# GpSimd sums of a softmax's exponentials, and wider VectorE instructions, in a decoder step

### What does this kernel compute?

```python
def fox_attention(q, k, v, f_q, f_k, qpos, kpos):            # forgetting attention
    ...
        s = jnp.einsum('bqhd,bkhd->bhqk', qb, k) * scale
        s = s + (jnp.swapaxes(fqb, 1, 2)[..., :, None] - fk_t[..., None, :])
        p = jax.nn.softmax(jnp.where(mask, s, -jnp.inf), axis=-1)
        return jnp.einsum('bhqk,bkhd->bqhd', p, v)

def stick_breaking_attention(q, k, v, qpos, kpos):
    ...
        z = jnp.einsum('bqhd,bkhd->bhqk', qb, k) * scale
        log_fail = jnp.where(mask, jax.nn.log_sigmoid(-z), 0.0)
        tail = lax.cumsum(log_fail, axis=3, reverse=True) - log_fail
        w = jnp.where(mask, jnp.exp(jax.nn.log_sigmoid(z) + tail), 0.0)
        return jnp.einsum('bhqk,bkhd->bqhd', w, v)
```

### What does the change do?

For the first five "f" heads GpSimd adds the eight tiles of exponentials by halves (8 to 4 to 2 to 1), and one matmul of ones with the remaining tile, issued ahead of the next "s" head's values, gives the sum over the keys. The sixth "f" head keeps its eight matmuls of ones, which now all write the same half of the columns. The division of a pair of heads moves: for the first two pairs it stands ahead of a later "s" head's output, and its reciprocal reads PSUM. The output of an "f" head is 130 columns wide instead of 260. The maximum over the eight tiles, one reduction before, becomes four element-wise maxima; the sums of later tiles, six additions of 130 columns before, become four, two of them of 390 columns. ScalarE biases the tiles in another order and signals twice per head.

```diff
--- before.py
+++ after.py
@@ -121,7 +121,7 @@
         ada_ring = sb("ada_ring", [P, NA, KT * UC])
         area_k = sb("area_k", [P, 2 * WT * NT])
         area_v = sb("area_v", [P, 3 * LT * NT])
-        area_p = sb("area_p", [P, 3 * LT * NT])
+        area_p = sb("area_p", [P, 6 * TT * NQ])
         vec = sb("vec", [P, NVEC])
         con = sb("con", [P, NCON])
         gate_w = sb("gate_w", [P, 2 * LT, P])
@@ -145,9 +145,9 @@
         nfk = sb("nfk", [P, TT, H])
         neg_max = sb("neg_max", [P, 2])
         key_max = sb("key_max", [P, NQ])
-        fox_out = sb("fox_out", [P, 2 * NQ])
+        fox_out = sb("fox_out", [P, NQ])
         row_inv = sb("row_inv", [P, NQ])
-        odd_sum = sb("odd_sum", [P, 2 * NQ])
+        odd_sum = sb("odd_sum", [P, NQ])
         decay = sb("decay", [P, 3, LT])
         small = sb("small", [P, NOUT])
         v_smp = small[:, OUT["s_v"]]
@@ -186,6 +186,8 @@
         gi, aa, a2 = [area_p[:, n * LT * NT:(n + 1) * LT * NT].rearrange("p (t n) -> p t n", t=LT) for n in range(3)]
         stick, probs0, probs1, zf, later = [area_p[:, n * TT * NQ:(n + 1) * TT * NQ].rearrange("p (t q) -> p t q", t=TT) for n in range(5)]
         probs = (probs0, probs1)
+        tree = area_p[:, 5 * TT * NQ + 4 * NQ:5 * TT * NQ + 8 * NQ].rearrange("p (t q) -> p t q", t=4)
+        top = area_p[:, 5 * TT * NQ:5 * TT * NQ + 4 * NQ].rearrange("p (t q) -> p t q", t=4)
 
         res = area_k[:, 0:KT * NX].rearrange("p (k n) -> p k n", k=KT)
         cen = area_k[:, KT * NX:2 * KT * NX].rearrange("p (k n) -> p k n", k=KT)
@@ -226,6 +228,7 @@
         qk_mm, mid_mm, pv_mm, tr_mm = [sem(n) for n in ("qk_mm", "mid_mm", "pv_mm", "tr_mm")]
         clipped, logged, stick_ready, later_ready, fox_top, max_ready, biased, shifted, soft_ready, fox_done, pv_out = [
             sem(n) for n in ("clipped", "logged", "stick_ready", "later_ready", "fox_top", "max_ready", "biased", "shifted", "soft_ready", "fox_done", "pv_out")]
+        row_sum, sum_mm = sem("row_sum"), sem("sum_mm")
         qb_mm, qb_out, idx_ready = [sem(n) for n in ("qb_mm", "qb_out", "idx_ready")]
         page_full = [sem(n) for n in ("fox_k_full", "sb_k_full", "fox_v_full", "sb_v_full", "logf_full")]
         d_prod, d_score, d_clip, d_log, d_later_ready, d_sum_mm, d_top_ready, d_tr_mm, d_max_ready, d_bc_mm, d_zt, d_exp, d_tot, d_tot_mm, d_weights, d_pv_mm, d_pv_out, d_pv_tr, d_pair_ready, d_done = [
@@ -384,6 +387,15 @@
             pool.wait_ge(v_act, TT * 3 // 2)
             pool.wait_ge(v_dve, TT * 3 // 2)
             g.dma_start(o["v"], vals[:, TT - 1]).then_inc(kept, 16)
+
+            for n in range(H - 1):
+
+                pool.wait_ge(soft_ready, 2 * n + 2)
+                if n:
+                    pool.wait_ge(sum_mm, n)
+                step(g.tensor_tensor(tree[:, 0:4], probs1[:, 0:4], probs1[:, 4:8], ALU.add))
+                step(g.tensor_tensor(tree[:, 0:2], tree[:, 0:2], tree[:, 2:4], ALU.add))
+                g.tensor_tensor(tree[:, 0], tree[:, 0], tree[:, 1], ALU.add).then_inc(row_sum, 1)
             pool.wait_ge(small_ready, 1)
             g.dma_start(o["small"], small[:]).then_inc(small_stored, 16)
 
@@ -638,8 +650,12 @@
                     for piece, sl in reversed(score_banks(s)):
                         v.tensor_scalar(shaped(stick, sl), piece, BIG, None, ALU.min).then_inc(clipped, 1)
                     return
-                dve.wait_ge(biased, s // 2 + 1)
-                v.tensor_reduce(key_max[:], zf.rearrange("p t q -> p q t"), AX.X, ALU.max).then_inc(fox_top, 1)
+                for n in (0, 2):
+                    dve.wait_ge(biased, s // 2 * 2 + n // 2 + 1)
+                    last = v.tensor_tensor(top[:, n:n + 2], zf[:, n:n + 2], zf[:, n + 4:n + 6], ALU.max)
+                step(last)
+                step(v.tensor_tensor(top[:, 0:2], top[:, 0:2], top[:, 2:4], ALU.max))
+                v.tensor_tensor(key_max[:], top[:, 0], top[:, 1], ALU.max).then_inc(fox_top, 1)
 
             def head_stick(s):
 
@@ -647,10 +663,12 @@
                     dve.wait_ge(logged, s // 2 * 2 + n + 1)
                     step(v.tensor_tensor(shaped(stick, sl), piece, shaped(stick, sl), ALU.max))
                 dve.sem_inc(stick_ready, 1)
-                step(v.tensor_tensor(later[:, TT - 3], stick[:, TT - 2], stick[:, TT - 1], ALU.add))
-                for t in range(TT - 4, -1, -1):
-                    step(v.tensor_tensor(later[:, t], later[:, t + 1], stick[:, t + 1], ALU.add))
-                dve.sem_inc(later_ready, 1)
+                pair = stick.rearrange("p (n j) q -> p n j q", j=2)
+                odd = later[:, 0:6].rearrange("p (n j) q -> p n j q", j=2)
+                step(v.tensor_tensor(odd[:, :, 1], pair[:, 1:4, 0], pair[:, 1:4, 1], ALU.add))
+                step(v.tensor_tensor(later[:, 3], later[:, 3], later[:, 5], ALU.add))
+                step(v.tensor_tensor(later[:, 1], later[:, 1], later[:, 3], ALU.add))
+                v.tensor_tensor(odd[:, :, 0], odd[:, :, 1], pair[:, 0:3, 1], ALU.add).then_inc(later_ready, 1)
 
 
             between = {9: [(sample_values, 0), (forget_gates, 0)], 11: [(forget_gates, 1)], 13: [(forget_gates, 2), (sample, 2)],
@@ -682,21 +700,28 @@
                 largest = ps[:, 3 * (s % 2) + 2, MAX0:MAX0 + NQ].rearrange("p (a q) -> p a q", a=1).to_broadcast([P, TT, NQ])
                 v.tensor_tensor(zf, zf, largest, ALU.add).then_inc(shifted, 1)
 
+            def fox_ratio(h):
+
+                step(v.reciprocal(row_inv[:], ps[:, 7, NQ:2 * NQ]))
+                v.tensor_tensor(mix[:, h // 2, 0:NQ], fox_out[:], row_inv[:], ALU.mult).then_inc(fox_done, 1)
+
             def head_out(s):
                 kind, h = HEADS[s]
                 rows = head_rows(h)
                 dve.wait_ge(pv_mm, s + 1)
+                if kind == "s" and h and h % 2 == 0:
+
+                    fox_ratio(h - 1)
                 if kind == "s":
                     step(v.tensor_copy(odd_sum[rows, 0:NQ], ps[head_rows(h + 1), 7, 0:NQ]))
                     v.tensor_tensor(mix[rows, WT + h // 2, 0:NQ], ps[rows, 7, 0:NQ], odd_sum[rows, 0:NQ], ALU.add).then_inc(pv_out, 1)
                     return
 
-                step(v.tensor_copy(odd_sum[rows], ps[head_rows(h + 1), 7, 0:2 * NQ]))
-                step(v.tensor_tensor(fox_out[rows], ps[rows, 7, 0:2 * NQ], odd_sum[rows], ALU.add))
+                step(v.tensor_copy(odd_sum[rows, 0:NQ], ps[head_rows(h + 1), 7, 0:NQ]))
+                step(v.tensor_tensor(fox_out[rows], ps[rows, 7, 0:NQ], odd_sum[rows, 0:NQ], ALU.add))
+                if h == H - 1:
+                    fox_ratio(h)
                 dve.sem_inc(pv_out, 1)
-                if h % 2:
-                    step(v.reciprocal(row_inv[:], fox_out[:, NQ:2 * NQ]))
-                    v.tensor_tensor(mix[:, h // 2, 0:NQ], fox_out[:, 0:NQ], row_inv[:], ALU.mult).then_inc(fox_done, 1)
 
             for s in range(NH + 2):
                 if s == 3:
@@ -924,9 +949,10 @@
                 act.wait_ge(qk_mm, s + 1)
                 if s >= 2:
                     act.wait_ge(soft_ready, s - 1)
-                for t in range(TT):
+                for n, t in enumerate((0, 4, 1, 5, 2, 6, 3, 7)):
                     last = a.activation(zf[:, t], score(s, t), ACT.Identity, bias=nfk[:, t, HEADS[s][1]:HEADS[s][1] + 1])
-                last.then_inc(biased, 1)
+                    if n in (3, 7):
+                        last.then_inc(biased, 1)
 
             def head_first(s):
 
@@ -963,6 +989,8 @@
                 kind, h = HEADS[s]
                 if s >= 2:
                     act.wait_ge(pv_mm, s - 1)
+                    if kind == "f":
+                        act.wait_ge(row_sum, s // 2)
                 if kind == "s":
                     act.wait_ge(mid_mm, s + 1)
                     for piece, sl in score_banks(s):
@@ -1276,15 +1304,20 @@
                 pe.wait_ge(soft_ready, s + 1)
                 if s:
                     pe.wait_ge(pv_out, s)
+                if kind == "s" and h:
+
+                    rows = head_rows(h - 1)
+                    pe.wait_ge(row_sum, h)
+                    mm(ps[rows, 7, NQ:2 * NQ], ones[:, 0:HD], tree[:, 0], start=True, stop=True, skip_group_check=True).then_inc(sum_mm, 1)
                 first = (W if kind == "s" else 0) + h * HD
                 for t in range(TT):
 
                     last = mm(ps[t % 2 * HD:t % 2 * HD + HD, 7, 0:NQ], vals[:, t, first:first + HD], probs[s % 2][:, t],
                               start=t < 2, stop=t >= TT - 2, skip_group_check=True)
-                if kind == "f":
+                if kind == "f" and h == H - 1:
                     for t in range(TT):
-                        last = mm(ps[t % 2 * HD:t % 2 * HD + HD, 7, NQ:2 * NQ], ones[:, 0:HD], probs[s % 2][:, t],
-                                  start=t < 2, stop=t >= TT - 2, skip_group_check=True)
+                        last = mm(ps[head_rows(h), 7, NQ:2 * NQ], ones[:, 0:HD], probs[s % 2][:, t],
```

(1 more changed line is left out.)

### What did one profiled run look like?

The page is one execution under the profiler, slowest core; times in us unless marked ns, Lnnn a source line. Parts: engine busy times, 40 slices in busy tenths (PEclk is TensorE's granted clock), DMA queues, the critical chain, the costliest instruction groups (busy, mean ns, idle before and its releaser), DMA issues.

```text
span 505.3 us, 9073 instructions; the slowest of 8 cores (501.2 to 505.3 us)
## 1 busy us (share of the span) xinstructions
PE 471.2 (93%) x3929; PEld 382.9 (76%) x3929; DVE 195.0 (39%) x514; ACT 131.0 (26%) x310; POOL 21.6 (4%) x15
## 2 busy tenths in 40 slices
PE   2699999999999999999999999999999999999990
PEld 1355695666666588888886777777999999999980
DVE  1111340239875000122125778774386222222253
ACT  1122560124162111011005555552051111111131
POOL 1000000119010000000000000000000000000000
PEclk9999999999999999999999999999999999999996
DMA  8999999650072120202005855550869999999802
GB/s 223 333 318 310 331 281 330 203 175 5 1 240 93 45 71 1 84 0 82 3 1 174 275 167 168 168 167 5 257 183 288 291 292 293 300 289 298 258 7 42
DMA packets 13576, 89.09 MB, mean 176 GB/s; under 512 B 1696, under 2 KB 2864, under 8 KB 3296
## 3 DMA queue, kind: packets, MB, share of 16 engines
q1 hardware_dynamic: 12672, 81.34, 52.4%
q0 software_dynamic: 864, 7.17, 4.7%
HBM read 87.12 MB, written 1.38 MB: 175 GB/s over the span
## 4 chain that ended last, share of the span: by engine, by line
PE 89%; DVE 4%; DMA 3%; ACT 1%; issue 1%; SPq 0%; DVEq 0%
PE ps L1241 17%; PE ps L1133 17%; PE ps L1386 16%; PE ps L1396 8%; PE ps L1067 6%; DMA area_k<-in_w_x 3%; PE ps L1364 3%; PE ps L1136 3%; PE ps L1261 2%; PE ps L1213 2%; PE ps L1308 2%; PE ps L1048 2%; PE ps L1282 2%; PE ps L1265 2%; PE ps L1115 1%; PE ps L1286 1%
## 5 line engine op out<-in xcount | busy, mean ns | idle before, releaser
L1241 PE MATMUL ps<-ring,area_h 128*128 128x256 f32 (+1 forms) x384 | 86.5, 383 | 1.1 <-ACT area_k L886 1.1
L1133 PE MATMUL ps<-area_h,ring 128*64 128x342 f32 (+1 forms) x768 | 85.0, 380 | 0.0
L1241 PEld LDWEIGHTS ps<-ring,area_h 128*128 128x128 f32 x384 | 71.9, 190 | 13.8 <-issue 1.9
L1133 PEld LDWEIGHTS ps<-area_h,ring 128*64 128x64 f32 x768 | 53.4, 136 | 29.5 <-issue 4.5
L1386 PE MATMUL ps<-area_k,ring 128*128 128x131 f32 (+1 forms) x640 | 73.4, 275 | 0.0
L1386 PEld LDWEIGHTS ps<-area_k,ring 128*128 128x128 f32 x640 | 72.6, 191 | 0.0
L1396 PE MATMUL ps<-area_h,ring 128*128 128x129 f32 x352 | 40.9, 275 | 0.0
L1396 PEld LDWEIGHTS ps<-area_h,ring 128*128 128x128 f32 x352 | 40.1, 192 | 0.0
L1067 PE MATMUL ps<-area_h,area_k 128*128 128x342 f32 x96 | 33.9, 499 | 5.3 <-DMA area_k<-in_w_x 3.9
L800 DVE TENSOR_SCALAR area_p<-area_v,vec 128x131 f32<-128x131 f32 x22 | 6.4, 289 | 70.5 <-ACT area_v L1009 70.4
L1067 PEld LDWEIGHTS ps<-area_h,area_k 128*128 128x128 f32 x96 | 18.8, 207 | 17.6 <-issue 7.7
(11 more groups left out here) (260 smaller groups left out, 589.5 us busy)
## 6 DMA issues: line engine op xcount, KB each, us to landing
ring<-in_w_up SPq DMA_DIRECT2D x22, 1024.0 KB, 6.2
ada_ring<-in_w_ada SPq DMA_DIRECT2D x12, 1024.0 KB, 11.2
area_h<-in_w_ada SPq DMA_DIRECT2D x12, 1024.0 KB, 5.4
ring<-in_w_down SPq DMA_DIRECT2D x11, 1024.0 KB, 6.4
area_h<-in_x SPq DMA_DIRECT2D x4, 1026.0 KB, 13.0
ring<-in_w_out SPq DMA_DIRECT2D x4, 1024.0 KB, 5.5
ring<-in_w_q SPq DMA_DIRECT2D x3, 1024.0 KB, 16.7
ring<-in_w_k SPq DMA_DIRECT2D x3, 1024.0 KB, 14.1
```

What stands on the lines that cost most here:

```text
L1133: last = mm(ps[j * HD:j * HD + HD, b + bank, off:off + cols], w[:, k, half + h * HD:half + h * HD + HD], hT[:, k, j * (HK - 1) + at:j * (H ...
L1241: last = mm(ps[:, n % 6, 0:v_cols(u)], hT[:, k, t * P:t * P + P], w[:, k], start=k == 0, stop=k == KT - 1)
```

### How long did it take before?

| | |
|---|---|
| time, median of 3 runs | 506.08 us (505.66 to 507.27) |
| the profiled execution: its time | 507.08 us |
| its span on the slowest core (the cores: 501.2 to 505.3) | 505.3 us |
| busy in the span: PE, PEld, DVE, ACT, POOL | 471.2, 382.9, 195.0, 131.0, 21.6 us |
| granted TensorE clock of the cores | 0.991 to 0.994 of full speed |
| chain that ended last: PE, DVE, DMA, ACT | 89%, 4%, 3%, 1% of the span |
| in the heads, 276 to 349 us: PE, DVE, ACT, POOL busy | 69.54, 53.55, 37.85, 0.00 of 73.00 us |

### What happened to the run time?

The edit cost 0.81% of the run time.

The changed kernel is slower: 510.3 us, the median of its undisturbed runs (509.7 to 511.6), against 506.1 us; the ratio is 1.0081, 95% interval 1.0063 to 1.0099.

What follows compares the result with a forecast made beforehand. The prediction took TensorE to set the pace in the twelve heads, with later stages moving along. Its terms, -4.5 + 0.4 + 0.9 - 0.7 + 0.6 = -3.3 us, gave 502.8 us, range 501.3 to 504.7.

Steps and rivals of the forecast that it cites:

- The step that failed: GpSimd's additions in the heads: about 2.1 us per head, with over ten to spare, so no cost was counted.
- The rival: GpSimd's adds, 5 x 2.1 us, hold up VectorE on the path at half speed: about 508 us; chance of slower 0.05.
- The sum for TensorE: In the twelve heads, matmul time taken out and waits for VectorE moved: -3.3 us in all.
- the matmul terms: TensorE in the heads: -4.5 us for ones removed, +0.4 for their replacements, +0.9 for the sixth forgetting head's ones.
- the last head's ones in one half of the columns: Sixth forgetting head: 16 matmul records at 0.11 us take 1.8 us instead of 0.9, +0.9 us.
- The other two terms: VectorE in the heads: -0.7 us of TensorE's waits at the shift's maxima, +0.6 us for the reciprocal's new place.
- the wait for the shift's maxima: TensorE's 1.0 us of waits there shrinks by 0.7 us, as the reciprocal no longer stands ahead of the maxima.
- the moved reciprocal: On VectorE before a stick-breaking head's output: 0.98 + 0.30 us against 0.9 us slack, about 0.3 us twice, +0.6 us.
- The wide VectorE forms: VectorE in the heads: the 2.04 us maximum lies beside the path, its saving only widens slack; no term in the sum.

### Why was the prediction wrong: GpSimd's additions hold up VectorE's on the path?

The prediction was 502.8 us (501.3 to 504.7), faster than the 506.1 us before; the kernel took 510.3 us. The main cause of the slowdown is that GpSimd's fifteen additions fall on VectorE's additions of later tiles, and these, each with both operands in SBUF, do not proceed until GpSimd's current instruction is done. With GpSimd's additions taken away the kernel takes 503.1 us; with all of them kept but started 5.5 us after the end of the exponentials that they add (313.94 against 308.41 us in one head) instead of at once, beside VectorE instructions that read PSUM, 503.4 us. So the meeting, not the work, costs 7 us.

- **The step that failed** is that GpSimd's work costs nothing because it has over ten microseconds until its sum is needed. Its own time was somewhat more than forecast (1.29 + 0.94 + 0.41 = 2.6 us per head, forecast 2.1), and its sum did come in time. But ScalarE's exponentials release GpSimd 0.16 to 0.19 us before VectorE starts the later tiles, in each of five heads. VectorE's first three additions take 1.525, 0.711 and 0.455 us instead of 0.566, 0.295 and 0.295: 1.54 us more per head, 7.7 us in all. Of that 6.9 us reach the path: TensorE's suffix matmuls wait 5.2 us for the last addition, their five groups are 0.27 us longer each behind such a wait, and TensorE waits 0.3 us once more, for VectorE's output of a head.
- **The rival** that was priced at 508 us, with a chance of 0.05 for slower, GpSimd holding up VectorE on the path, is what happened. It was taken as half speed for 10 us; VectorE stood still instead, for what was left of each of GpSimd's instructions. That its price came near is luck, as it rests on a half speed that no trace shows. The Trainium skill, SBUF — State Buffer, section Who interferes with whom, says that a VectorE instruction with two SBUF inputs contends with a GpSimd instruction that reads SBUF; its section Summary: rules for kernel authors says that the second one to issue then blocks until the first finishes. The traces agree: with narrow additions on VectorE, one of 130 columns lasted 1.26 us instead of 0.295 and ended 0.16 us after GpSimd's, while an addition of one PSUM operand took 0.28 us beside GpSimd, no more than without. GpSimd waits too where VectorE is first: its second addition took 0.94 us in the changed kernel and 0.73 us when started later.
- **The sum for TensorE** was near, for its matmuls by reasoning and for its waits by luck. With GpSimd's additions started later the heads took 72.6 us instead of 75.7, -3.1 us, where the prediction had -3.3, and the whole kernel 0.9945 of the time before, -2.8 us. TensorE's busy time in the heads fell from 72.2 to 69.1 us, all of the 3.1; the matmul terms forecast -3.2, and the last head's ones in one half of the columns measured 1.78 us instead of 0.89, as forecast. The other two terms cancelled: the wait for the shift's maxima shrank by 0.4 us, not 0.7, while the waits of the score matmuls grew from 1.2 to 1.9 us; the moved reciprocal, charged 0.6 us, cost nothing on the path without the collision, and with it TensorE waited 0.3 us, once, for the output behind it.
- **The wide VectorE forms** were rightly left out of the sum: alone they give a ratio of 1.0003 (0.9993 to 1.0012).

In the heads both engines add within one buffer, so the buffer could be the cause instead of the place of the operands. The trace of the kernel before shows that no shared buffer is needed: it had the collision in it, off the path. In an earlier stage GpSimd multiplies in other buffers than VectorE's (start us, length us):

```profile
114.02 5.56 DVE L483 TENSOR_SCALAR area_v<-area_v,decay 128x1026 f32<-128x1026 f32 x1 [1.85 <-ACT area_v L890]
118.99 7.17 POOL L378 TENSOR_TENSOR ada_ring<-ada_ring,q_bc 128x3072 f32<-128x3072 f32 x1
119.49 7.76 DVE L485 TENSOR_TENSOR area_p<-area_p,area_v 128x1026 f32<-128x1026 f32 x1
...
145.99 0.76 DVE L483 TENSOR_SCALAR area_v<-area_v,decay 128x1026 f32<-128x1026 f32 x1 [1.07 <-ACT area_v L890]
...
147.29 1.23 DVE L485 TENSOR_TENSOR area_p<-area_p,area_v 128x1026 f32<-128x1026 f32 x1 [0.55 <-ACT area_p L890]
```

The same line of VectorE, in the same buffers, takes 7.76 us beside GpSimd and 1.23 us with GpSimd idle. The multiplication by a scalar, with one SBUF tensor as its input, is held too: 5.56 us beside GpSimd's multiplication ahead of that one (112.32 to 119.02 us), 0.76 us with GpSimd idle. So two SBUF inputs are not the only form that is held.

### What carries over to other kernels?

Work that is moved to an idle GpSimd has to be placed against VectorE's timeline, not only against the time at which its result is needed: look up which VectorE instructions that take their inputs from SBUF run after the semaphore that releases GpSimd, and whether one of them is on the path. If so, release it by a later event, here one wait on a semaphore that VectorE already raised, so that it runs beside instructions that read PSUM; that turned 0.8% slower into 0.55% faster. And in a profile, two instructions of one shape and one engine with different durations are the first thing to look for: here one line took 7.76 and 1.23 us in the kernel before the change.

### What did the runs show of the hardware?

A VectorE addition of two SBUF operands that starts behind a GpSimd addition ends a fixed time after GpSimd's end, about 0.16 us for 130 columns and 0.42 us for 390, whatever was left of GpSimd's instruction (1.1, 0.6 and 0.3 us): it is held whole, not slowed. A VectorE multiplication of 1026 columns beside GpSimd's of 3072, in other buffers, ended 1.09 us after it, of the 1.23 us that it takes alone. Splitting VectorE's work into narrow instructions did not help either: with six additions of 130 columns the kernel took 511.3 us. Sixteen matmul records that all write one half of the columns took 1.78 us, and 0.89 us where they alternate between two halves. Where VectorE did not hold them, GpSimd's additions took 1.29 us for 520 columns, 0.73 for 260 and 0.41 for 130, 2.5, 2.8 and 3.2 ns per column, against 2.2 ns in a multiplication of 3072 (6.70 us for the first of two; the second, 7.17 us, started while VectorE's multiplication ran).
